# Second unit of the GLU: sums of squares over channel blocks by TensorE into PSUM instead of GpSimd additions

**Profiler page.** One profiled execution on the slowest core, in us unless ns is written; L12 is line 12 of the kernel. 1 busy time (PEld: TensorE's weight loads), 2 busy tenths in 40 slices (PEclk: granted clock), 3 DMA queues, 4 the chain that ended last, 5 costly groups with the idle time before them and its releaser, 6 DMA issues.

```text
span 2941.6 us, 43805 instructions; the slowest of 8 cores (2926.6 to 2941.6 us)
## 1 busy us (share of the span) xinstructions
PE 2673.0 (91%) x14635; PEld 1303.9 (44%) x14892; DVE 1723.3 (59%) x2704; ACT 773.8 (26%) x1482; POOL 462.5 (16%) x408
## 2 busy tenths in 40 slices
PE   1565999998678999999999999999899999999997
PEld 1355444454334554444444444444344444444443
DVE  6856478999586775154455455455545545545546
ACT  1367234555354553300100100103310010010013
POOL 1110033223442321000000000001400000000004
PEclk9997999998899999999999999999999999999999
DMA  9998879898827334455555644445974444444445
GB/s 222 175 280 218 173 156 199 180 178 157 208 52 187 144 142 131 72 95 92 100 87 93 108 72 87 82 100 106 257 129 73 84 74 73 83 75 72 82 77 172
DMA packets 185735, 378.47 MB, mean 129 GB/s; under 512 B 20704, under 2 KB 60448, under 8 KB 173616
## 3 DMA queue, kind: packets, MB, share of 16 engines
q0 software_dynamic: 105248, 207.63, 43.7%
q1 hardware_dynamic: 80272, 168.02, 18.1%
HBM read 508.18 MB, written 75.04 MB: 198 GB/s over the span
## 4 chain that ended last, share of the span: by engine, by line
PE 75%; DMA 10%; DVE 7%; issue 4%; POOL 2%; ACT 2%; SPq 0%; DVEq 0%; ACTq 0%; POOLq 0%
PE PS L1891 29%; PE PS L1916 27%; DMA SB<-w_ada 5%; PE PS L1820 4%; PE PS L1082 3%; PE PS L1093 3%; DMA rec<-SB 2%; PE PS L1101 2%; PE PS L1935 2%; DMA SB<-w_out 1%; POOL SB L1785 1%; PE PS L1149 1%; PE PS L581 1%; DMA SB<-w_glu 1%; DVE SB L873 1%
## 5 line engine op out<-in xcount | busy, mean ns | idle before, releaser
L1891 PE MATMUL PS<-SB 128*128 128x512 bf16 x4010 | 884.1, 379 | 4.7 <-issue 0.2
L1916 PE MATMUL PS<-SB 128*128 128x512 bf16 x3763 | 832.6, 380 | 14.0 <-ACT SB L2014 7.5
L2152 DVE TENSOR_TENSOR SB<-PS,SB 128x512 f32<-128x512 f32 x928 | 636.0, 690 | 153.6 <-DVE SB L2152 91.3
L2138 DVE TENSOR_TENSOR SB<-SB 128x512 bf16<-128x512 f32 x256 | 181.2, 708 | 755.8 <-ACT SB L2050 755.8
L1891 PEld LDWEIGHTS PS<-SB 128*128 128x128 bf16 x4096 | 400.3, 98 | 481.5 <-issue 1.2
L1916 PEld LDWEIGHTS PS<-SB 128*128 128x128 bf16 x3840 | 376.1, 98 | 465.6 <-issue 14.9
L2050 ACT ACTIVATE SB<-PS 128x512 f32<-128x512 f32 x256 | 152.8, 597 | 1221.5 <-PE PS L1891 1174.2
L1680 POOL DMA_DIRECT2D SB<-w_ff x128 | 95.1, 743 | 1464.9 <-PE PS L1916 733.1
L1820 PE MATMUL PS<-SB 128*128 128x512 bf16 x1001 | 223.9, 382 | 11.7 <-DMA SB<-w_out 10.3
L1820 PEld LDWEIGHTS PS<-SB 128*128 128x128 bf16 x1024 | 100.6, 98 | 130.7 <-issue 15.2
L1101 PE MATMUL PS<-SB 128*128 128x512 bf16 x489 | 116.7, 389 | 2.4 <-issue 0.9
(11 more groups left out here) (200 smaller groups left out, 2292.6 us busy)
## 6 DMA issues: line engine op xcount, KB each, us to landing
SB<-w_ff POOLq DMA_DIRECT2D x128, 1024.0 KB, 8.4
SB<-w_ada POOLq DMA_DIRECT2D x80, 512.0 KB, 11.3
SB<-xp SPq DMA_DIRECT2D x16, 1024.0 KB, 6.6
ys<-SB SPq DMA_DIRECT2D x16, 1024.0 KB, 4.9
yp<-SB SPq DMA_DIRECT2D x15, 1024.0 KB, 4.2
SB<-rec SPq DMA_DIRECT2D x32, 386.0 KB, 6.9
rec<-SB SPq DMA_DIRECT2D x16, 516.0 KB, 16.6
SB<-xs SPq DMA_DIRECT2D x8, 1024.0 KB, 44.9
```

The lines of the kernel that those rows point to most:

```text
L1891: mm = e.matmul(PS[(G * 8 + i) % 4][:, :], lhsT=wv[:, k, (cc % 2) * 128:(cc % 2 + 1) * 128], rhs=HTU[u][k][:, th * 512:(th + 1) * 512], st ...
L1916: mm = e.matmul(PS[4 + n % 4][:, :], lhsT=AT[G % 2][:, cc, t * 128:(t + 1) * 128], rhs=wv[:, cc, (nb % 2) * 512:(nb % 2 + 1) * 512], start ...
L2138: done.inc(e.tensor_tensor(out=AT[G % 2][:, cc, th * 512:(th + 1) * 512], in0=R, in1=R, op=ALU.mult), ("sq", G, i))
L2152: done.inc(e.tensor_tensor(out=fsl, in0=PS[bank][:, :], in1=fsl, op=ALU.add), ("f", G, n))
```

**Old kernel.**

| | us |
|---|---|
| median of 3 executions | 2949.73 (2949.61 to 3372.03) |
| the profiled execution, its own time | 2943.17 |
| its span (slowest core, core 6) | 2941.6 |
| spans of the 8 cores | 2926.6 to 2941.6 |
| TensorE busy | 2673.0 (91%) |
| VectorE / ScalarE / GpSimd busy | 1723.3 / 773.8 / 462.5 |

**Task.**

```python
y = jax.nn.gelu(y)                                   # stored before this stage
y = y * jax.nn.sigmoid(y @ w_glu + b_glu)            # GLU, 1024 channels
mix = jnp.concatenate([rmsnorm(y_a, g_out_a), rmsnorm(y_b, g_out_b)], axis=-1) @ w_out
x = x + gate_m * rmsnorm(mix, g_post_mix)
```

**Patch.** GpSimd adds squares for unit 0 alone. For unit 1 each squared tile is multiplied by ones in fp32 as soon as it is there, and the eight blocks of a half accumulate in PSUM bank 6 or 7. Tile i's sum follows product i + 2 in TensorE's order; the sums of tiles 30 and 31 come after the first two projections. The first of these sums (i = 16) waits for `rr` and `grow`, since banks 6 and 7 hold other things until then. The issue of WO 2 and 3 no longer has additions of unit 1 ahead of it on GpSimd.

```diff
-        for i in range(32):
+        for i in range(16):
             glu_acc(e, i)
-            if i == 27:
-                e.wait_ge(ac.sem, ac["mt", 0, 7])
-                for j in (2, 3):
-                    wo_load(e, j)
+        e.wait_ge(ac.sem, ac["mt", 0, 7])
+        for j in (2, 3):
+            wo_load(e, j)
...
             product(i, range(8))
             if i == 16:
                 glu_total(e, 0)
+            if i >= 18:
+                glu_sum(e, i - 2)
...
-            e.wait_ge(po.sem, po["acc", 16 * u + 14 + th])
-            done.inc(e.matmul(PS[4 + 2 * u + th][:, :], lhsT=ONESF, rhs=ACCB[2 * u + th], start=True, stop=True), ("mb", u, th))
+            e.wait_ge(po.sem, po["acc", 14 + th])
+            done.inc(e.matmul(PS[4 + th][:, :], lhsT=ONESF, rhs=ACCB[th], start=True, stop=True), ("mb", u, th))
+
+    def glu_sum(e, i):
+
+        done, ac, dv = C("glu_pe"), C("glu_act"), C("glu_dve")
+        o, th = divmod(i - 16, 2)
+        if i == 16:
+            e.wait_ge(ac.sem, ac["rr"])
+            e.wait_ge(dv.sem, dv["grow"])
+        e.wait_ge(ac.sem, ac["sqb", i])
+        done.inc(e.matmul(PS[6 + th][:, :], lhsT=ONESF, rhs=SQB[i % 2], start=(o == 0), stop=(o == 7)), ("sum", i))
+        if o == 7:
+            done.at["mb", 1, th] = done.n
...
-        if o and i >= 4:
-            j = i - 2 if (i - 2) % 16 >= 2 else i - 4 if (i - 4) >= 0 else None
-            if j is not None and (j % 16) >= 2:
-                e.wait_ge(po.sem, po["acc", j])
-        if i == 16:
-            ns = C("st_ns", 16)
-            e.wait_ge(ns.sem, ns["ns"])
-        done.inc(e.activation(out=SQB[i % 2] if o else ACCB[a], in_=YG[u][:, o, th * 512:(th + 1) * 512], func=AF.Square), ("sqb", i))
+        if 4 <= i < 18:
+            j = min(i - 2, 14 + i % 2)
+            e.wait_ge(po.sem, po["acc", j])
+        elif i >= 18:
+            e.wait_ge(pe_.sem, pe_["sum", i - 2])
+        done.inc(e.activation(out=SQB[i % 2] if o or u else ACCB[th], in_=YG[u][:, o, th * 512:(th + 1) * 512], func=AF.Square), ("sqb", i))
...
                 if (i, nb) == (0, 1):
-                    glu_total(e, 1)
+                    glu_sum(e, 30)
+                    glu_sum(e, 31)
```

More of the change, by code:

```diff
@@ L1496, in pe_glu @@
                 glu_total(e, 0)
+            if i >= 18:
+                glu_sum(e, i - 2)
     MA_BANK = (4, 5, 7, 4)
     def glu_total(e, u):
-        done, ac, po, dv = C("glu_pe"), C("glu_act"), C("glu_pool"), C("glu_dve")
+        done, ac, po = C("glu_pe"), C("glu_act"), C("glu_pool")
         for th in range(2):
             e.wait_ge(ac.sem, ac["mae", 3])
-            if u == 1 and th == 0:
-                e.wait_ge(ac.sem, ac["rr"])
-                e.wait_ge(dv.sem, dv["grow"])
-            e.wait_ge(po.sem, po["acc", 16 * u + 14 + th])
-            done.inc(e.matmul(PS[4 + 2 * u + th][:, :], lhsT=ONESF, rhs=ACCB[2 * u + th], start=True, stop=True), ("mb", u, th))
+            e.wait_ge(po.sem, po["acc", 14 + th])
[10 more added lines that the diff above has]
+            done.at["mb", 1, th] = done.n
     def act_glu(e):
@@ L1553, in glu_square @@
         u, (o, th) = i // 16, divmod(i % 16, 2)
-        a = 2 * u + th
+        pe_ = C("glu_pe")
         e.wait_ge(dv.sem, dv["yg", i])
-        if o and i >= 4:
-            j = i - 2 if (i - 2) % 16 >= 2 else i - 4 if (i - 4) >= 0 else None
-            if j is not None and (j % 16) >= 2:
-                e.wait_ge(po.sem, po["acc", j])
-        if i == 16:
-            ns = C("st_ns", 16)
-            e.wait_ge(ns.sem, ns["ns"])
-        done.inc(e.activation(out=SQB[i % 2] if o else ACCB[a], in_=YG[u][:, o, th * 512:(th + 1) * 512], func=AF.Square), ("sqb", i))
+        if 4 <= i < 18:
[4 more added lines that the diff above has]
+        done.inc(e.activation(out=SQB[i % 2] if o or u else ACCB[th], in_=YG[u][:, o, th * 512:(th + 1) * 512], func=AF.Square), ("sqb", i))
     def glu_ratio_act(e, u):
@@ L1633, in glu_quot @@
             e.wait_ge(pe_.sem, pe_["mb", u, th])
+            if u:
+                ns = C("st_ns", 16)
+                e.wait_ge(ns.sem, ns["ns"])
             done.inc(e.tensor_scalar(out=ACCB[a], in0=PS[4 + a][:, :], scalar1=1.0 / 1024.0, scalar2=EPS, op0=ALU.mult, op1=ALU.add),
```

**Outcome.** Run time stayed within half a per cent, up by 0.28%.

The changed kernel took 2959.19 us, median of 20 executions, against 2952.33 us for the kernel before in the same series. The ratio is 1.0028, 95% interval 1.0020 to 1.0036: about 8 us slower. The medians are over all executions, the ratio over the fast ones alone, so the two medians differ by 6.9 us and the ratio stands for about 8. Forecast were 2960 us and +10 us.

A forecast was written before the change was run, and what follows sets the result against it. TensorE, gapless from about 902 us, was taken to bound the end, so delay there delays the end. A 6.5 us later return from the eviction wait and about 3 for the clock gave +10 on 2949.7: 2960 us, between 2951 and 2969.

The forecast's parts named there:

- The order: GLU, unit 1: first sum, behind product 18, waits for rr; TensorE stands still from about 828 to 838 us.
- Its price of 3 us for that clock: GLU, TensorE after standing still for rr: about 3 us more for a low clock after the idle time.
- The sum up to the evictions: Unit 1's tail: sums near 885 us instead of 873.7, MTB tiles 906 instead of 894.8, evictions 908.5 instead of 902.3.
- The output weights' load: Load of WO 2 and 3: product 26 about 3.5 us later, no additions ahead, so starts about when it did.
- The low clock behind the second wait: TensorE after token tile 0's projections, waiting for the third bank's eviction: 6.5 us, and about 3 for the clock.
- the rows' slip of 11 us: Tail: the gates' rows, loaded only after the MTB tiles, slip by 11 us as well.
- The strongest way to the other side: VectorE and ScalarE without GpSimd, and an earlier WO load, gain more than TensorE's sums cost: 2946 us; no separate chance.

**Why the prediction was right.**

The forecast was +10 us, to 2960 us; the kernel took 2959.19 us, a ratio of 1.0028 (1.0020 to 1.0036). Times below are counted from VectorE's read of unit 0's sums, medians of eight cores.

**The main cause** is 14 fp32 matmuls net, put in front of work that unit 1's norm waits for. TensorE takes 0.86 us for each between products; a product (eight bf16 matmuls) takes 1.72. With 12 of the 16 sums left out and everything else as changed, unit 1's sums were read at +46.34 us instead of +57.02, and the kernel took 1.0002 (0.9986 to 1.0017) of the time before. So the loss stands and falls with TensorE's time for the sums. The Trainium skill, FP8 and Floating Point Precision, section TensorE Precision Notes, says that true fp32 takes four passes through the array; the trace agrees, with 0.86 us for one fp32 matmul of 512 columns against 1.72 us for eight bf16 ones, 0.215 each: four times as much.

**The order: right.** The prediction said that the first sum, behind product 18, waits for `rr`, which shares its PSUM bank, and that TensorE then stands still for ten microseconds in which it ran four products ahead before. It stood still for 11.14 us, against 5.73 before, and began again at the low clock (0.50 of full in the 5.5 us behind the wait): 2.04 us for the first sum, 3.62 for the eight matmuls behind it. Its price of 3 us for that clock was read from a row of 31 matmuls in 9.74 us, set against 6.7 at full rate; the row is four products, 32 matmuls of which the trace lacks one, so 7.07 at full rate and 2.7 us. With the bank emptied early, two products and two sums ran inside the wait and unit 1's sums were read 4.4 us earlier. Yet with the stand-still in place and most sums left out, the read was where it was before the change. So the 4.4 us of the order lie within the loss and do not come on top of it: the stand-still hurts because, with the sums, TensorE has no gap left in which to catch up.

**The sum up to the evictions: right.** Forecast: unit 1's sums 11 us later, the MTB tiles 11 us later, the evictions of token tile 0 about 6 us. Measured: 10.8, 11.1, and 7.1 for the last eviction. The last is less than the first two since before the change it waited for the output weights (4.61 us of idle time on ScalarE), and the delay uses up that slack first.

**The output weights' load: right.** It was to start about when it did. It was issued at +38.2 us (core 3), +38.6 before (core 6). Moving it ahead of GpSimd's additions in the kernel before, the change's other part alone, gave a ratio of 1.0003 (0.9989 to 1.0017). In the traces the end came 1.2 us earlier, which is less than the cores of one execution differ.

**The low clock behind the second wait: mis-sized, and TensorE is not alone there.** The prediction let TensorE carry the delay to the end: it comes back 6.5 us late from its wait for ScalarE's evictions, and about 3 us are added for its low clock. After the change TensorE comes back at +80.84 us. Before, it went on from the same place when the last eviction of token tile 0 started, at +73.60. That is 7.2 us. From there to the last but one group of transposes it has no idle time on any core. Its next 96 matmuls take 23.0 us in the median (granted clock 0.83 over 910 to 930 us of core 3), against 20.88 at the high clock: 2.2 us, and not 3. Together 9.4, and the last transposes of the stage come 9.3 us later.

But a second chain runs level with TensorE: the norm of token tile 0 on VectorE, ScalarE and GpSimd. In the kernel before, with 12 sums left out and with the early load alone, the last transposes come 226.3 us behind the start of that norm on all 24 cores (226.29 to 226.35), so this distance looks like a floor. After the change it is 226.3 to 228.5 us, 227.4 in the median. So TensorE at the low clock came 0 to 2.2 us behind what the norm allowed, 1.1 us in the median, and a high clock alone could have given back no more than that. When the wait was filled with 7 us of unused matmuls, those 96 matmuls ran at the high clock on six cores, and there the distance was 226.3 to 226.6 us. The norm itself starts 7.6 us later after the change: 7.1 from the eviction, the rest from a new wait for the gate's rows, which are loaded only behind the last MTB tile (0.30 to 2.78 us, by core). That the rows' slip of 11 us would be felt was named in the prediction but had no price. It moved the norm, but TensorE is the later of the two chains on seven of the eight cores, so the rows held up the last transposes on one core only, core 7, where they were 2.78 us late.

**The strongest way to the other side** was that VectorE and ScalarE, free of GpSimd, gain more than the sums cost. The relief is real. These are VectorE's gate multiplications of unit 1, before (core 6) and after (core 3):

```profile
851.78 1.75 DVE L1626 TENSOR_TENSOR SB<-SB 128x512 f32<-128x512 f32 x1
```

```profile
863.63 0.69 DVE L1634 TENSOR_TENSOR SB<-SB 128x512 f32<-128x512 f32 x1 [0.69 <-ACT SB L1551]
```

Each is 1.06 us shorter. Beside the first of them GpSimd was adding; its timeline before, core 6:

```profile
851.63 1.35 POOL L1446 TENSOR_TENSOR SB<-SB 128x512 f32<-128x512 f32 x1 [1.53 <-ACT SB L1563]
```

After the change there are no additions beside them. The Trainium skill, SBUF — State Buffer, section SBUF: two separate sides, says that a VectorE operation with two SBUF inputs and a GpSimd one that reads SBUF take turns on a shared pair of ports; the trace agrees, 1.75 us beside GpSimd's additions and 0.69 without. But most of the gain went off the path: a tile took 2.88 us before, by VectorE, and takes 2.58 now, by TensorE (1.72 + 0.86), and VectorE waits 0.69 us for ScalarE at each. For the last five tiles, which came 1.68 us apart before, the 2.58 is a loss. The relief shows once the sums are gone: with 12 of them left out TensorE runs on at 1.72 us a tile, and the kernel makes up the whole stand-still.

**What to carry to other kernels.**

Before moving a reduction from a side engine to TensorE, add its matmuls to what TensorE already has per tile: 1.72 + 0.86 us was slower than the pace at which the tile's other engines could follow, and the last result of that stream stood at the head of a serial tail. Look at what the target PSUM bank still holds: a first matmul that must wait for the bank also holds back every product behind it in the queue. And trace a delay up to the chains that fix the next stage; here TensorE and the norm of one token tile ran level, so help for one of them alone (a higher clock, an earlier weight load) moved the end by little.

**What the runs showed of the hardware.**

- TensorE's clock can fall when the engine is already busy again. With 32 unused matmuls put into the second wait, TensorE stood still for 2.42 us on core 5 after a long busy stretch. The granted clock was 1.00 around the idle time and 0.50 (1.2 GHz) from 910.44 to 912.44 us, over a microsecond after it had gone on at 909.28. Its 96 matmuls took 22.57 us. On core 1 of the same run, after gaps of 0.70 and 1.56 us, the clock stayed at full and they took 20.88 us.
- On the six cores of that run where the 96 matmuls took 20.88 us, the idle time right ahead of them was between nothing and 1.77 us; on cores 5 and 7, which took 22.57 us, it was 2.42 us.
